# Pacing the first fifteen row gathers of an expert-retrieval layer against the last query tiles

### Which function is being tuned?

```python
q = (xblk @ w_q).reshape(t, PEER_HEADS, 2, PEER_D_HALF)
s = jnp.einsum('thpd,hpnd->thpn', q, subkeys).astype(jnp.float32)
sv, si = lax.top_k(s, PEER_TOPK)
cand = (sv[:, :, 0, :, None] + sv[:, :, 1, None, :]).reshape(...)
cand_id = (si[:, :, 0, :, None] * PEER_N_KEYS + si[:, :, 1, None, :]).reshape(...)
top_s, top_pos = lax.top_k(cand, PEER_TOPK)
experts = jnp.take_along_axis(cand_id, top_pos, axis=-1)
g = jax.nn.softmax(top_s, axis=-1)
a = jax.nn.gelu(jnp.einsum('thkd,td->thk', u_tab[experts], xblk))
y = jnp.einsum('thk,thkd->td', g * a, v_tab[experts])
```

### What was edited?

Gathers 0 to 14, all of them u tiles, each get one more wait ahead of their issue. Gathers 0 and 1 wait until query tiles 12 and 13 (one transfer of 2 MB) are in the ring, gather 2 until tile 14 is, gather 3 until tile 15 is, and gathers 4 to 14 each until the gather three places ahead has landed. All waits that were there stay.

```diff
 LAG = 15
+IN_FLIGHT = 3
 GROUP = 4
...
             for g, (what, tile) in enumerate(GATHERS):
...
                 pool.wait_ge(*freed(G0 + g - SLOTS))
+                if g < 2:
+                    pool.wait_ge(*landed(G0 - 4))
+                elif g < 4:
+                    pool.wait_ge(last_in[g - 2], 16)
+                elif g < LAG:
+                    pool.wait_ge(*landed(G0 + g - IN_FLIGHT))
```

### What did one profiled run look like?

How to read it: one execution, slowest core, us unless ns; L and a number is a source line. 1 busy time by engine, 2 the same in 40 slices (tenths; PEclk the granted TensorE clock), 3 DMA queues, 4 the chain that set the end, 5 groups by cost and what they waited for, 6 DMA issues and landing times. The chain is left out here.

```text
span 406.8 us, 4442 instructions; the slowest of 8 cores (399.1 to 406.8 us)
## 1 busy us (share of the span) xinstructions
PE 291.5 (72%) x1607; PEld 110.1 (27%) x1607; DVE 185.8 (46%) x518; ACT 72.1 (18%) x196; POOL 74.5 (18%) x93
## 2 busy tenths in 40 slices
PE   4879699999996454654757158688949796666755
PEld 1435364453321101221314132232312221111001
DVE  2280333510022002556815879999998774530001
ACT  2220323211020000002003043243323332110000
POOL 2000200000030000000553002123335544341000
PEclk9989789998998855866586555555687967555555
DMA  7999999999999999999999998689999999999993
GB/s 211 313 321 342 330 346 335 325 339 344 318 346 342 345 329 342 330 346 337 338 340 333 345 332 295 205 253 305 335 326 326 338 336 336 329 324 346 342 323 133
DMA packets 16750, 129.98 MB, mean 320 GB/s; under 512 B 2480, under 2 KB 3120, under 8 KB 5556
## 3 DMA queue, kind: packets, MB, share of 16 engines
q1 hardware_dynamic: 7352, 66.48, 49.1%
q0 software_dynamic: 9376, 63.22, 46.6%
HBM read 133.32 MB, written 0.26 MB: 328 GB/s over the span
## 5 line engine op out<-in xcount | busy, mean ns | idle before, releaser
L754 DVE CUSTOM_DVE_ANT_0 sq<-ring,psum 128x1024 f32<-128x1024 f32 x64 | 75.5, 1217 | 28.0 <-DMA ring<-in_peer_u,idx 14.3
L1089 PE MATMUL psum<-xt,ht 96*128 96x512 bf16 x128 | 55.1, 537 | 18.8 <-DVE dot L754 15.5
L1161 PE MATMUL psum<-ring,ht 128*32 128x512 f32 x248 | 51.9, 922 | 16.3 <-DMA ring<-in_peer_v,idx_v 16.3
L390 POOL DMA_INDIRECT ring<-in_peer_u,idx x32 | 30.2, 944 | 98.4 <-DVE idx L777 74.2
L387 POOL DMA_INDIRECT ring<-in_peer_v,idx_v x31 | 30.8, 995 | 81.7 <-DVE dot L754 52.1
L840 PE MATMUL psum<-ring,xt 128*32 128x256 f32 x256 | 28.4, 556 | 22.7 <-DMA ring<-in_w_pq 17.7
L981 PE MATMUL psum<-ring,ht 128*128 128x512 f32 x64 | 33.0, 640 | 0.0
L840 PE MATMUL psum<-ring,mixt 128*32 128x512 f32 x128 | 22.2, 831 | 14.2 <-DMA ring<-in_w_out 14.2
L1089 PEld LDWEIGHTS psum<-xt,ht 96*128 96x128 bf16 x128 | 9.3, 110 | 63.7 <-DVE dot L754 48.2
L866 PE MATMUL psum<-ring,ht 128*128 128x320 f32 x64 | 23.9, 500 | 0.0
L494 ACT ACTIVATE dot_act<-dot 128x1 f32<-128x1 f32 x32 | 9.4, 294 | 73.0 <-DVE dot L754 70.0
(11 more groups left out here) (234 smaller groups left out, 297.9 us busy)
## 6 DMA issues: line engine op xcount, KB each, us to landing
ring<-in_w_z SPq DMA_DIRECT2D x8, 2048.0 KB, 32.3
ring<-in_w_out SPq DMA_DIRECT2D x8, 2048.0 KB, 27.7
ring<-in_w_pq SPq DMA_DIRECT2D x7, 2048.0 KB, 42.3
ring<-in_w_lat SPq DMA_DIRECT2D x8, 832.0 KB, 19.5
ring<-in_w_uq SPq DMA_DIRECT2D x4, 768.0 KB, 27.2
xt<-in_xt SPq DMA_DIRECT2D x4, 512.0 KB, 11.9
ring<-in_w_ukv SPq DMA_DIRECT2D x2, 1024.0 KB, 26.9
ring<-in_w_pq SPq DMA_DIRECT2D x2, 1024.0 KB
```

The costliest lines, as they stand in the source:

```text
L390: G.indirect_dma_start(ring[:, (G0 + g) % SLOTS, :], None, d["peer_u"], bass.IndirectOffsetOnAxis(idx[:, half, pair:pair + 1], 0)).then_in ...
L754: V.tensor_tensor_reduce(junk[:, cs], ring[:, use % SLOTS, cs], psum[:, 4 + 2 * a:6 + 2 * a, :].rearrange("p b n -> p (b n)"), 1.0, 0.0, A ...
L1089: ins = MM(bank[4 + j], pick_row[0:PARTS * T, n % PAIRS].rearrange("p a n -> p (a n)"), x_rows[0:PARTS * T, QC * j:QC * (j + 1)], start=Tr ...
L1161: ins = MM(psum[T * j:T * (j + 1), 2, :], coefs[:, n, :], w[:, :, j, :], start=n == 0, stop=n == TILES - 2)
```

### How fast was the old version?

| | |
|---|---|
| time, median of 3 runs | 407.01 us (406.59 to 407.06) |
| profiled execution, its own time | 408.6 us |
| its span on the slowest core (core 1) | 406.8 us |
| spans of the 8 cores | 399.1 to 406.8 us |
| busy: TensorE, VectorE, ScalarE, GpSimd | 72%, 46%, 18%, 18% |
| moved by DMA | 129.98 MB, mean 320 GB/s |

### What happened to the run time?

The edit saved 1.2% of the run time.

The changed kernel took 402.07 us (median of 5 runs, 401.48 to 403.13) against 406.59 us before (5 runs, 405.03 to 407.06). The ratio is 0.9883, with a 95% interval of 0.9854 to 0.9912: 4.8 us faster by the ratio, 4.5 us by the medians. (Times are medians over all runs, and ratios leave out the runs in which one die was slower at a lower clock, so the two can differ a little.) It lies within the range that was predicted, but the traces show that it came about in another way than the prediction says.

The account below looks back on a forecast made before the run. The prediction took transfers to bound the kernel from 243.5 us to its end: 407.0 us, less 5 for the smaller hole, plus 1.5 for imbalance under a short queue, gives 403.5 us; 8 in 10 between 400.3 and 408.0 us.

Parts of the forecast that it names:

- The end is bound by transfers, and a hole in them behind the second retrieval is what can be gained.: After dot products resume at 243.5 us, transfers bound the kernel; about 6.3 us of them go unused in 31.5 us.
- The last query tiles are late because up to twelve megabytes of gathers compete with them for the transfer engines.: From 200 us: holding those gathers back lets tiles land by about 208 us, TensorE finish by about 211 instead of 216.4.
- The first gathered rows land at about 212.5 us and become the new limit, so the retrieval gains 5 us.: On VectorE: first dot product starts at 212.5 us, done by 215.2; second retrieval starts near 215.7 instead of 220.6 us.
- The hole shrinks by 5 us: In transfers behind the second retrieval: dot products and later gathers move about 5 us earlier, taking 5 us off the time.
- 1.5 us for a short queue: Paced gathers, three in flight: an allowance of 1.5 us added to the time for imbalance among the transfer engines.
- The strongest way to the other side: Fifteen gathers at a tenth less bandwidth cost 5 us, retrieval gains only 2: about 410 us; slower by over 0.2%: 0.19.

### Why the prediction gave the right time for partly the wrong reason

The prediction said 403.5 us, and 402.07 us were measured. The main cause of the gain is that fewer gathers are in flight at once. With the gathers issued back to back, 12 or 13 were in flight at the peak (by the arrivals on cores 4 to 6), TensorE's matmuls dripped, and its signals of completion came 7 to 11 us late on the four cores of one die, which are the slowest cores. That put the second retrieval back to between 219.2 and 222.4 us there, so far that the transfer engines ran out of work behind it. With the pacing alone, three gathers in flight and no wait for any tile, the kernel took 401.07 us, a ratio of 0.9887, that of the change (0.9883); with the waits for the tiles alone and no pacing it took 404.88 us, a ratio of 0.9986, no difference from before that can be shown.

Point by point:

- *The end is bound by transfers, and a hole in them behind the second retrieval is what can be gained.* Right. The stretch from 243.5 to 275 us went from 80% and 252 GB/s to 99% and 335 GB/s. With the changed kernel's retrieval put back by 11 us on VectorE, all pacing kept, a hole came back (87%, 288 GB/s) and the kernel took 408.82 us.
- *The last query tiles are late because up to twelve megabytes of gathers compete with them for the transfer engines.* This is the step that failed. On the slowest core before, the last tile but one was in the ring at 204.6 us, and TensorE needed until 214.0 us for matmuls that take 1 to 2 us; the signal of the products ahead of it, done at 204.7 us, was recorded at 213.1 us. The cores of the other die had the same gathers to move and no such delay, and began the retrieval at 210.7 to 215.7 us instead of 219.2 to 222.4 us. Where the tiles were protected and the gathers left in a burst, the tiles were done at 206.2 us on the slowest core, and ScalarE there sat idle for 13.3 us behind them, until a signal from TensorE that was 12.2 us late. Competition for bytes exists (core 5 before, on the die without the delay, waited 4.8 us for its last tile), but it didn't set the time.
- *The first gathered rows land at about 212.5 us and become the new limit, so the retrieval gains 5 us.* Wrong, by the same mistake: the first dot product started at 213.2 us before because of the late signal; the last arrival of its rows that the trace records is at 207.85 us. After, it ran at 206.7 us, TensorE was done with the tiles at 205.8 us (216.4 before, about 211 predicted), and the retrieval gained 11.2 us.
- *The hole shrinks by 5 us.* It closed. By the rates, (1 - 252/335) of 31.5 us is 7.8 us. About 5 of the 11 us by which the retrieval moved were spare: with it put back by 5 us the kernel took 401.47 us, a ratio of 0.9913 with an interval (0.9878 to 0.9948) that covers the change's 0.9883.
- *1.5 us for a short queue.* No row before the change gave this allowance, and it was too little: the new hole took 2.8 us of transfers on core 2 (284 GB/s in the ten microseconds from 196 us and 297 in the next ten, against 342 and 333 on the slowest core before), and 3.6 us on core 5, which is as slow (252 and 301 GB/s). With six gathers in flight instead of three and no wait for the tiles both stretches ran at 329 GB/s, and the kernel took 398.58 us, ratio 0.9823. That was on another chip, and the interval (0.9792 to 0.9853) touches that of three in flight (0.9843 to 0.9931), so that six beat three is likely, but not shown beyond doubt.

The sum was 5 less 1.5 us. The rates of core 2 give 7.8 less 2.8, or 5.0 us, against 4.8 us measured; those of core 5 (330 GB/s in the stretch from 243.5 us) give 7.4 less 3.6, or 3.8 us. So two terms were too small on opposite sides, and the error of each hid that of the other: that the time came out so near was in part luck.

The strongest way to the other side, that three gathers in flight don't fill the transfer engines, was real but small: 300 GB/s on core 2 and 308 on core 5 from 203.6 to 216.4 us instead of 332, then 338 to 340 GB/s on core 5 and 320 to 334 on core 2 in the three slices from 220 us on. Combined with a late retrieval it did make the kernel slower than before, but only when 11 us of idle work were put into VectorE.

What stays open is why one die's TensorE falls behind while many gathers are in flight. The slow die was cores 0 to 3 on one chip and cores 4 to 7 on another, so it is not a matter of this program's split. The traces of the slow die are also incomplete, and in the same way in every kernel: before, its cores have 2739 to 2766 semaphore records each and the other four 2877 to 2879; after, 2735 to 2781 and 2878 to 2880. What lacks is missing only from about the first gather on, up to the end, and among the records of VectorE and of the transfers too. So the recording itself may take part in the delay. But the missing records are there with three gathers in flight as well, where the retrieval isn't late; by themselves they don't make it late. No run here separates the two. The Trainium skill, page "NOTIFIC — the notification-queue block", section "7.1 Overflow: three behaviours, one of which stalls the engine", says that the unit that writes such records can, in one of its settings, hold up the engine that produces them when a ring of records is full. No run here shows whether it does so in this kernel.

### What carries over to other kernels?

Before laying a late step to competition for bandwidth, look at whether its operands were there: a tile whose first matmul has run has its data, and gaps within it are something else. Put the cores side by side; four that run the same program under the same load without the delay rule out every cause that they share. And a limit on gathers in flight should be tried at several depths: here 3 in flight on one chip and 6 and 9 on another gave ratios of 0.9887, 0.9823 and 0.9958 to the kernel without a limit, where 12 or 13 were in flight at the most. A short queue lost transfers, and a long one had TensorE's signals late.

### What did the runs show of the hardware?

- A signal from TensorE to ScalarE came 12.2 us after its matmuls had ended (209.6 to 221.87 us) while eleven gathers of 1 MB were issued at 1.2 us each, on one core of a die. VectorE's recorded signals on that core followed within 0.1 us up to 209.7 us; after that it had none to give until 222 us.
- How late the signals come goes with the number of gathers in flight. The two counts that release the first dot product came, on the cores of the slow die, 7.3 to 10.8 us late without a limit, 3.6 to 11.0 us with nine, 1.9 to 4.0 us with six, and at most 0.02 us with three and no wait for tiles (up to 0.8 us in the changed kernel). On the other die none came over 0.1 us late.
- Only one die of a chip shows it, the granted clocks being equal (0.725 and 0.725 before), and its cores' spans are 5.8 to 7.3 us longer before (401.6 against 395.8 us on one chip, 402.5 against 395.2 us on the other).
- After the change the dies are level (398.1 and 398.6 us over its 5 runs). The waits for the tiles are not free on the cores that had no delay: with them alone cores 4 to 7 took 397.5 us against 395.8 us before, on the same chip.
